# Streaming the second layer's conditioning weights through an fp32 buffer of their own

**Profile.** How to read it: one execution, slowest core, us unless ns; L and a number is a source line. 1 busy time by engine, 2 the same in 40 slices (tenths; PEclk the granted TensorE clock), 3 DMA queues, 4 the chain that set the end, 5 groups by cost and what they waited for, 6 DMA issues and landing times.

```text
span 11457.8 us, 158564 instructions; the slowest of 8 cores (11407.6 to 11457.8 us)
## 1 busy us (share of the span) xinstructions
PE 9994.9 (87%) x67776; PEld 6447.3 (56%) x67776; DVE 5417.5 (47%) x4506; ACT 2930.8 (26%) x2669; POOL 841.7 (7%) x788
## 2 busy tenths in 40 slices
PE   1377777989994999999994999999996799999998
PEld 1245554656662666556662666565663466565665
DVE  3333333245457544335547554425456645424545
ACT  1111112122233222222224222312223322312223
POOL 1001010000000000000000000000000000000000
PEclk8688888989996999999997999999997899999999
DMA  9756666545553554555553455464554355455554
GB/s 153 89 71 88 92 84 85 70 62 74 74 74 79 74 74 69 71 63 74 74 75 89 65 76 74 63 74 63 74 75 103 50 74 74 66 71 67 74 74 81
DMA packets 1399879, 875.87 MB, mean 76 GB/s; under 512 B 14608, under 2 KB 1382672, under 8 KB 1399184
## 3 DMA queue, kind: packets, MB, share of 16 engines
q0 software_dynamic: 1380608, 796.97, 52.9%
q1 hardware_dynamic: 18576, 68.76, 1.7%
HBM read 1629.04 MB, written 33.55 MB: 145 GB/s over the span
## 4 chain that ended last, share of the span: by engine, by line
PE 83%; DMA 8%; DVE 4%; ACT 3%; issue 2%; SPq 0%; another core or an unknown queue 0%; POOL 0%; DVEq 0%; ACTq 0%; POOLq 0%
PE PS L140 83%; DMA WR<-ada_w 3%; DMA WR<-up_w 2%; ACT H L277 2%; DMA WR<-down_w 1%; DVE RSTD L265 1%; DVE MID L340 1%; DVE TMP L275 1%; DMA X<-xT 0%; DMA outT<-TMP 0%; DVE TMP L340 0%; PE PS L175 0%; ACT TMP L514 0%; SPq L532 0%; DMA WR<-pool_w 0%
## 5 line engine op out<-in xcount | busy, mean ns | idle before, releaser
L140 PE MATMUL PS<-H,WR 128*128 128x352 bf16 x43776 | 6698.9, 316 | 762.5 <-DMA WR<-up_w 216.0
L140 PEld LDWEIGHTS PS<-H,WR 128*128 128x128 bf16 x43776 | 4299.4, 99 | 3152.3 <-issue 871.2
L140 PE MATMUL PS<-MID,WR 128*128 128x352 bf16 x19968 | 3015.2, 314 | 93.5 <-DMA WR<-down_w 92.7
L140 PEld LDWEIGHTS PS<-MID,WR 128*128 128x128 bf16 x19968 | 1960.6, 98 | 1134.5 <-issue 95.0
L290 DVE TENSOR_TENSOR X<-X,TMP 128x1056 f32<-128x1056 f32 x896 | 1126.7, 1258 | 1983.7 <-ACT TMP L154 1983.1
L151 ACT ACTIVATE TMP<-PS 128x1056 f32<-128x1056 f32 x896 | 940.9, 1050 | 3928.5 <-PE PS L140 3928.5
L297 DVE TENSOR_SCALAR TMP<-TMP,VEC 128x1056 f32<-128x1056 f32 x768 | 660.9, 861 | 2366.2 <-ACT TMP L151 2359.2
L154 ACT ACTIVATE TMP<-PS,DER 128x1056 f32<-128x1056 f32 x896 | 1021.7, 1140 | 2307.2 <-PE PS L140 2231.6
L300 DVE SCALAR_TENSOR_TENSOR TMP<-TMP,VEC 128x1055 f32<-128x1055 f32 x768 | 1012.1, 1318 | 81.9 <-DVE TMP L297 2.3
L303 DVE SCALAR_TENSOR_TENSOR TMP<-TMP,VEC 128x1054 f32<-128x1054 f32 x768 | 1011.2, 1317 | 80.9 <-DVE TMP L300 1.4
L126 POOL DMA_DIRECT2D WR<-up_w x352 | 407.5, 1158 | 5513.2 <-PE PS L140 4857.2
(11 more groups left out here) (46 smaller groups left out, 1312.4 us busy)
## 6 DMA issues: line engine op xcount, KB each, us to landing
WR<-up_w POOLq DMA_DIRECT2D x352, 1024.0 KB, 9.2
WR<-down_w POOLq DMA_DIRECT2D x160, 1024.0 KB, 8.3
WR<-ada_w POOLq DMA_DIRECT2D x96, 1024.0 KB, 21.9
WR<-bcx_w POOLq DMA_DIRECT2D x96, 1024.0 KB, 10.7
X<-xT SPq DMA_DIRECT2D x64, 528.0 KB, 12.4
WR<-sout_w POOLq DMA_DIRECT2D x32, 1024.0 KB, 10.8
outT<-TMP SPq DMA_DIRECT2D x64, 512.0 KB, 5.0
WR<-down_w POOLq DMA_DIRECT2D x32, 512.0 KB, 5.6
```

The source lines that it names most:

```text
L140: ins = e.matmul(self.PS[:, bank * 512:bank * 512 + BW], lhsT, rhs_fn(b), start=first, stop=last)
```

**Timings so far.**

- time, median of 2 runs: 12490.31 us (11970.43 and 13010.19)
- profiled execution, its own time: 11459.36 us
- span of its slowest core: 11457.8 us
- TensorE busy with matmuls: 9994.9 us, 87%
- VectorE / ScalarE / GpSimd busy: 47% / 26% / 7%
- matmuls of `c` with ada_w (L175): 3072, 92.5 us busy
- mean granted TensorE clock, core 0: 0.934
- chain that ended last: TensorE 83%, DMA 8%, DVE 4%, ACT 3%

**Computes.**

```python
for i in range(DEPTH):                       # DEPTH = 2, D_MODEL = 2048
    mod = c @ ada_w[i] + ada_b[i]            # ada_w[i]: 2048 x 12288
    sh1, sc1, g1, sh2, sc2, g2 = jnp.split(mod, 6, axis=-1)
    h = modulate(rmsnorm(x, norm1_g[i]), sh1, sc1)
    y = pool_mixer(...) if i == 0 else short_conv_mixer(...)
    x = x + (1 + g1)[:, None, :] * y
    h = modulate(rmsnorm(x, norm2_g[i]), sh2, sc2)
    y = conv_ffn(h, up_w[i], fconv_w[i], fconv_b[i], down_w[i])   # d_ff = 5632
    x = x + (1 + g2)[:, None, :] * y
return rmsnorm(x, final_g)
```

**Patch.** The 48 pieces become 96, of 128 output features each. They go into a buffer of their own, ADAF, kept in fp32 (128 partitions x 16 x 128 elements, 1 MB in all), by SyncE's queue, without a conversion. There is one such buffer. The matmuls take both the weights and the vector `c` in fp32. A step is now made of 16 matmuls and one load; it is called after each up-projection chunk (8 times per full block instead of 4) and after each of the 16 groups of a down-projection block (instead of 4 times), one piece a call, until none are left.

```diff
-    def bg_step(self, iters_left):
-        if not self.bg_todo and self.bg_pending is None:
-            return
-        n = -(-len(self.bg_todo) // max(iters_left, 1)) if self.bg_todo else 1
-        for _ in range(max(n, 1)):
-            if self.bg_pending is not None:
-                self.ada_mm(*self.bg_pending)
-                self.bg_pending = None
-            if self.bg_todo:
-                l, j = self.bg_todo.pop(0)
-                s_, dst = self.ada_load(l, j)
-                self.bg_pending = (l, j, s_, dst)
+    def bg_step(self):
+        dst = self.ADAF
+        if self.bg_pending is not None:
+            l, m = self.bg_pending
+            self.bg_pending = None
...
+            for k in range(16):
+                def build(e, k=k, bank=part_bank, col=col):
+                    return e.matmul(self.PS[:, bank * 512 + col:bank * 512 + col + 1],
+                                    dst[:, k, :], self.vec("c", k, 1), start=(k == 0), stop=(k == 15))
+                self.op("pe", build, reads=[("ADAF",), ("VEC",)], writes=[("PS", part_bank)], signal=(k == 15))
+        if self.bg_todo:
+            l, m = self.bg_todo.pop(0)
+            srcv = self.ada_w[l, :, 128 * m:128 * m + 128].rearrange("(k p) n -> p k n", p=128)
+            self.op("sp", lambda e: e.dma_start(out=dst[:, :, :], in_=srcv), writes=[("ADAF",)], dma_sem=self.SA)
+            self.bg_pending = (l, m)
@@ in up_block, now inside the loop over e2 @@
-                self.bg_step((FC - j) // 2 + 24)
+                    self.bg_step()
@@ in down_block, now inside the loop over mc @@
-                self.bg_step(4 * (len(FFB) - 1 - b) + (3 - q) + (len(FFB) - 1 - b) * 4 + 1)
+                    self.bg_step()
@@ generate @@
-                self.bg_todo = [(1, j) for j in range(48)]
+                self.bg_todo = [(1, m) for m in range(96)]
...
+        g.ADAF = sb("ADAF", [128, 16, 128], F32)
```

More of the change, by code:

```diff
@@ L182, in ada_block @@
         self.ada_mm(l, j, s, dst)
-    def bg_step(self, iters_left):
-        if not self.bg_todo and self.bg_pending is None:
-            return
-        n = -(-len(self.bg_todo) // max(iters_left, 1)) if self.bg_todo else 1
-        for _ in range(max(n, 1)):
-            if self.bg_pending is not None:
-                self.ada_mm(*self.bg_pending)
-                self.bg_pending = None
-            if self.bg_todo:
-                l, j = self.bg_todo.pop(0)
-                s_, dst = self.ada_load(l, j)
-                self.bg_pending = (l, j, s_, dst)
+    def bg_step(self):
[3 more added lines that the diff above has]
+            self.bg_pending = None
+            part_bank = 6 if (m < 32 or 48 <= m < 80) else 7
+            col = m if m < 32 else (m - 32 if m < 48 else (m - 48 + 32 if m < 80 else m - 80 + 16))
+            for k in range(16):
[8 more added lines that the diff above has]
+            self.bg_pending = (l, m)
     def ada_part(self, l, part):
@@ L555, in generate @@
                 while self.bg_todo or self.bg_pending is not None:
-                    self.bg_step(1)
+                    self.bg_step()
                 for part in "abcd":
@@ L612, in build_program @@
         g.SV = es.enter_context(nc.semaphore("sv"))
+        g.SA = es.enter_context(nc.semaphore("sa"))
         g.generate()
```

**Forecast.** In the first tile's layer-0 MLP TensorE sets the pace but waits for weights. The terms -425 + 430 + 250 and some 50 us make 300 us slower, 2.6% of the profiled 11459 us; predicted 12700 us, range 11750 to 13300.

**After the run.** The edit cost 2.6% of the run time.

The kernel after the change takes 1.0265 times the time before (95% interval 1.0247 to 1.0283): it is slower. The profiled execution went from 11459.36 to 11771.5 us, its slowest core from 11457.8 to 11770.0 us. The plain medians are 12349.52 us before (10 runs) and 11965.62 us after (11 runs) and point the other way, because in many runs of either kernel the cores of one die showed a lower granted clock; the ratio leaves those out, and where a profiled execution has such a die, a core of the other is read.

A forecast was written before the change was run, and what follows sets the result against it.

The forecast's parts named there:

- The private buffer frees the slots and wins 425 us: First tile's layer-0 MLP: slots go back to prefetching, winning nearly all of at most some 425 us.
- The fp32 step costs 4.5 us, 430 us in all: Steps on TensorE: 16 fp32 one-column matmuls take an estimated 4.5 us; 96 steps add about 430 us.
- the prediction's lower bound: fp32 step on TensorE: at four times the bf16 cost, a step of 16 matmuls takes 1.9 us.
- One buffer makes TensorE wait 250 us in the down blocks: Down blocks: 8 us loads against 3.6 us groups; 56 steps wait 4 to 5 us each, about 250 us.
- A lower clock costs 50 us: Broken-up down blocks: a lower clock adds some 50 us.
- The strongest way to the other side: Steps cost 1.9 us, loads land in 5: 180 + 80 us against 425 won; profiled execution about 11290 us.
- The predicted time of 12700 us: Whole kernel: 12700 us, range 11750 to 13300; slower by over 2% 0.57, within 2% 0.3, faster by over 2% 0.13.

**Why the prediction was right.**

The main cause of the slowdown is the type of the steps' matmuls. With the steps' matmuls alone set back to bf16, and the fp32 transfers, the one buffer and the places of the steps kept, the kernel took 0.9925 times the time before instead of 1.0265, and the first layer-0 MLP 1282 us instead of 1692. The steps themselves gave back 405 us (457.0 us of matmuls against 52.4) and the large matmuls 87, which ran at the higher clock more of the time; the waits for the single buffer grew by 82, which leaves the 410.

Point by point, by the prediction's own sum (-425 for what the private buffer wins, +430 for fp32 steps, +250 for waits on the one buffer, +50 for a lower clock, rounded to 300 us slower; measured 312 in the profiled execution, 313 in this MLP):

- **The private buffer frees the slots and wins 425 us.** Right in kind, some 70 us too large. TensorE waited 216.0 us for up_w and 92.7 us for down_w in this MLP before, and not at all after; with 3 us more for conditioning pieces that is 312 us of waits. The old bf16 steps, 45 us, went away too. But the whole of the 425 us by which this MLP exceeds a later one was booked as won, and the other 80 us of it were a lower clock (1027.6 us of large matmuls against 947.8 for the same number), which the change did not win back. (The parts add up to a little over 425 because matmul records overlap and the later MLP has a little idle time too.)
- **The fp32 step costs 4.5 us, 430 us in all.** Near by number: 457.0 us, or 4.76 us a step. But the 4.5 was a guess that rested on no row, and it holds only as a mean. At full clock a step keeps TensorE busy for 3.63 us, 348 us for 96; the other 109 us are steps at the lower clock, up to 6.96 us each. The trace shows two records for each fp32 matmul, 109 ns apiece (3.49 us from the step's start to the next group's start, by 32), against one of 25 ns in bf16 (0.40 us by 16), so an fp32 matmul costs 218 ns, 8.7 times as much, where the prediction's lower bound had four times. The Trainium skill (TensorE: Matmul & The Clock Gate, "Weight-path perf modes") states that fast weight loading is on for 128 weights unless the input is fp32. A weight load here serves one column of output, and 109 against 25 ns go the way that it says; no run separates the weight load from the rest of the matmul. The Trainium skill (FP8 and Floating Point Precision, "TensorE Precision Notes") speaks of four passes for true fp32; the trace has two records for each, and no run here tells how many passes are in one.
- **One buffer makes TensorE wait 250 us in the down blocks.** Right in place, too large: 134.5 us over 57 waits, all but 9 us of them in the down blocks. The load took 7.5 us against the 8 assumed, but it was set against a group of 3.6 us; at the clock that was granted the groups took mostly 5 to 6.6 us and covered more of it. When the steps were made bf16 the waits did grow, to 216 us.
- **A lower clock costs 50 us.** Too small, and only part of the reason. The large matmuls took 1114.4 us, 87 more than before and 167 more than in a later MLP, besides the 109 us of the steps above. The prediction held the broken-up down blocks responsible. They are the larger part: there a group of 24 large matmuls took 5 to 6.6 us where 3.74 is full clock, in all about 105 us above full clock against some 45 in the up-projection blocks (estimates from the busy time of each block). The other part is the fp32 step itself: in up-projection blocks where nothing waits, groups of 96 large matmuls take mostly by turns 14.48 and 16.16 us (granted clock 1.00 and 0.89) behind fp32 steps, and all take 14.48 behind bf16 steps.

So the sum came out right in part by luck, because errors cancelled: the waits were taken 115 us too large, against a gain taken some 70 too large, a clock loss some 37 too small and steps 27 too small. The strongest way to the other side, a step of 1.9 us with loads that land in 5, did not come: both were slower, 3.49 us at the best clock and 7.5 us. The predicted time of 12700 us lies well above the median of 11965.62. It was set near the median of two timed runs before, 12490.31 us (adding the 300 us would give 12790), and the medians before were 12490, 12350 and 12121 us in three sets of runs, which is more scatter than the change is worth; only the difference of 2.6% was argued from the trace.

The waits are the second cause and the smaller one. With fp32 kept and the steps spread, one after every two groups in the down blocks, 120 us of the MLP went away, 49 of them waits, and the kernel took 1.0147 times the time before. With bf16 and the spread steps together it took 0.9832 times: that is what a buffer of its own was worth here, once its step no longer cost more than the waits it removed. Whether the gain comes from the buffer, from the other DMA queue or from the smaller pieces was not separated.

**What to carry to other kernels.**

A matmul of one output column needs a whole weight load for that column, and here its type set its cost: 218 ns in fp32, 25 ns in bf16. Where the precision allows it, keep streamed vector products in bf16, and if the data come as fp32 over a queue that does not convert, price that first. Taking a background stream out of a shared ring does free the ring, but a single buffer then needs enough work between its steps to cover a load while other loads are under way: with bf16 steps and the spread places, 7.3 us of matmuls between two steps of a down block against loads of 8.8 us in the median left 162 us of waits. A second half of the buffer was not tried. In a balance of a stage, compare the same large matmuls before and after: their time shows what the clock took, which no wait shows. Ask also which part of a stage's excess over a later pass of the same stage the change can reach: here 80 of 425 us were a lower clock, and stayed.

**What the runs showed of the hardware that was not expected.**

- TensorE can show no gap in the trace and still lose its clock: 3.5 us of fp32 one-column matmuls between groups of 14.5 to 16 us brought the granted clock of the next group down to 0.89 about every other time; 0.4 us of bf16 ones every 15 us did not in the up block shown.
- At the lower clock an fp32 step took 6.82 us from start to start instead of 3.49, nearly twice (granted clock 0.50 and 1.00): the fp32 step scales with the clock.
- A stride of two in the stationary operand (the upper halves of fp32 words read as bf16) cost nothing visible: 25 ns for each matmul, as with packed bf16 (0.80 us for 32).
